# Two modulation batches moved from the state space projections into the first four state space groups

### Which function is being tuned?

```python
c_act = jax.nn.silu(c)
mod = (c_act @ w_mod[l] + b_mod[l])[:, None, :]          # 2048 -> 6 * 2048
sh1, sc1, g1, sh2, sc2, g2 = jnp.split(mod, 6, axis=-1)
h = rmsnorm(x, norm1_w[l]) * (1.0 + sc1) + sh1
x = x + g1 * mixer(h, ...)      # projections, attention, conv + SSD in 8 groups, ssm_proj, ...
h = rmsnorm(x, norm2_w[l]) * (1.0 + sc2) + sh2
x = x + g2 * swiglu(h, ...)
```

### Which lines change?

Batches 12 and 13, eight pieces, leave `sp0`; two of them ride in each of groups 0 to 3, at DVE's steps j = 6 and 7. They get a buffer of their own, `mraw_s`, a ring of one piece, loaded behind chunks j = 8 and j = 9 of each group, and accumulators of their own, `macs`. Batches 14 to 17 are dealt anew: two to `sp0` and two to `sp1`, eight pieces each at every 1.5 chunks in place of twelve at every chunk. Batch 12 is summed by PE in group 2 and batch 13 in `sp0`. A new entry of `MWAIT` holds SP before the load of chunk `ssm0`+4 until the last transposed step sizes are out (`dt_ev`), since `mraw_s` overlays buffers of the attention.

```diff
+        mraw_s = sb("mraw_s", [P, 1, 4, 512], W + 32768)
+        macs = [sb(f"macs{n}", [P, 512], W + 45056 + 2048 * n) for n in range(2)]
...
-        MSTAGES = [(0, 12, mraw_a, 4), (12, 15, mraw_b, 4), (15, 18, mraw_b, 4), (18, 20, mraw_w, 2), (20, 24, mraw_c, 2)]
-        MACC = {n: (macc, macp)[n % 2] for n in range(24)}
+        MSTAGES = [(0, 12, mraw_a, 4), (12, 14, mraw_s, 1), (14, 16, mraw_b, 4), (16, 18, mraw_b, 4), (18, 20, mraw_w, 2), (20, 24, mraw_c, 2)]
+        MACC = {n: (macs if n in (12, 13) else (macc, macp))[n % 2] for n in range(24)}
         MPIECE = {}
-        for n0, c0, k, per in ((8, C0["qkv"] + 2, 16, 1.4), (12, C0["sp0"] + 4, 12, 1), (15, C0["sp1"] + 4, 12, 1), (18, C0["ga"] + 2, 4, 3),
+        for n0, c0, k, per in ((8, C0["qkv"] + 2, 16, 1.4), (12, C0["ssm0"] + 8, 2, 1), (12.5, C0["ssm0"] + 18, 2, 1), (13, C0["ssm0"] + 28, 2, 1),
+                               (13.5, C0["ssm0"] + 38, 2, 1), (14, C0["sp0"] + 4, 8, 1.5), (16, C0["sp1"] + 4, 8, 1.5), (18, C0["ga"] + 2, 4, 3),
                                (19, C0["wo"] + 2, 4, 2), (20, C0["fi"] + 4, 16, 4)):
             for i in range(k):
                 MPIECE.setdefault(c0 + int(i * per), []).append(int(4 * n0) + i)
-        MWAIT = {C0["sp0"] + 3: (grp, 5), C0["sp1"] + 3: (grp, 9), C0["fi"] + 3: (used, 2 * C0["fi"])}
+        MWAIT = {C0["ssm0"] + 3: (dt_ev, 1), C0["sp0"] + 3: (grp, 5), C0["sp1"] + 3: (grp, 9), C0["fi"] + 3: (used, 2 * C0["fi"])}
...
+        MLAST[13] = C0["sp0"] + 2
+        MSUM = {c + 1: n for n, c in MLAST.items() if n != 12}
+        MDONE = {c + 2: n for n, c in MLAST.items() if n != 12}
...
+                        if g == 2:
+                            mod_block(12, pw[:, 0, 400:404])
...
+                        if g == 2:
+                            mod_finish(12, pw[:, 0, 400:404])
...
                     if 5 <= j < 9:
                         stepped(j - 5)
+                    ride(C0[ph] + 10 * gg + j + 20 * i)
```

More of the change, by code:

```diff
@@ L375, in first_and_second_block @@
                 MPIECE.setdefault(c0 + int(i * per), []).append(int(4 * n0) + i)
-        MWAIT = {C0["sp0"] + 3: (grp, 5), C0["sp1"] + 3: (grp, 9), C0["fi"] + 3: (used, 2 * C0["fi"])}
+        MWAIT = {C0["ssm0"] + 3: (dt_ev, 1), C0["sp0"] + 3: (grp, 5), C0["sp1"] + 3: (grp, 9), C0["fi"] + 3: (used, 2 * C0["fi"])}
         MDVE = {c - 2: ms for c, ms in MPIECE.items()}
         MLAST = {m // 4: c for c, ms in MDVE.items() for m in ms if m % 4 == 3}
-        MSUM = {c + 1: n for n, c in MLAST.items()}
-        MDONE = {c + 2: n for n, c in MLAST.items()}
+        MLAST[13] = C0["sp0"] + 2
+        MSUM = {c + 1: n for n, c in MLAST.items() if n != 12}
+        MDONE = {c + 2: n for n, c in MLAST.items() if n != 12}
         MBY, _d = [], 0
@@ L535, in triple, with mod_block @@
                             mm.then_inc(used, 2)
-            def mod_block(n):
+            def mod_block(n, o=pw[:, 5, 0:4]):
                 pe.wait_ge(macc_ok, n + 1)
@@ L542, in mod_block @@
                 for j in range(4):
-                    mm = pe.matmul(pw[:, 5, j:j + 1], MACC[n][:, j * P:(j + 1) * P], ones[:, 0:1], start=True, stop=True)
+                    mm = pe.matmul(o[:, j:j + 1], MACC[n][:, j * P:(j + 1) * P], ones[:, 0:1], start=True, stop=True)
                 mm.then_inc(mod_mm, 1)
@@ L798, in _ @@
                 eight(f"sp{h}", ys, j0=3)
-                pe.wait_ge(mod_ok, 15 + 3 * h)
+                pe.wait_ge(mod_ok, 16 + 2 * h)
             for c in range(4):
@@ L1259, in _ @@
                 if h:
-                    act.wait_ge(mod_ok, 15)
+                    act.wait_ge(mod_ok, 16)
                 for i in range(0, 2):
@@ L1616, in mod_half, with mod_finish @@
                 dve.tensor_tensor(MACC[n][:, :], pw[:, 0, :], acc[:, :], ALU.add).then_inc(macc_ok, 1)
-            def mod_finish(n):
+            def mod_finish(n, o=pw[:, 5, 0:4]):
                 dve.wait_ge(mod_mm, n + 1)
                 b = MORDER[n]
-                dve.tensor_tensor(modT[:, 4 * b:4 * b + 4], pw[:, 5, 0:4], C("bmod", 4 * b, 4), ALU.add).then_inc(mod_ok, 1)
+                dve.tensor_tensor(modT[:, 4 * b:4 * b + 4], o, C("bmod", 4 * b, 4), ALU.add).then_inc(mod_ok, 1)
             def ride(c):
```

### What did one profiled run look like?

The page is one execution under the profiler, slowest core; times in us unless marked ns, Lnnn a source line. Parts: engine busy times, 40 slices in busy tenths (PEclk is TensorE's granted clock), DMA queues, the critical chain, the costliest instruction groups (busy, mean ns, idle before and its releaser), DMA issues.

```text
span 3401.7 us, 53696 instructions
## 1 busy us (share of the span) xinstructions
PE 3246.4 (95%) x22863; PEld 3001.9 (88%) x22863; DVE 2329.5 (68%) x2777; ACT 1465.0 (43%) x1484; POOL 0.2 (0%) x4
## 2 busy tenths in 40 slices
PE   6899999999999999799999999798999999999999
PEld 4788999989998898688888888698989999999988
DVE  6787467778777887677776555678755586555666
ACT  3233566635564343333333333354456444534333
POOL 0000000000000000000000000000000000000000
PEclk9999999999999999899999999898999999999999
DMA  8787545466455766466665555544543444445554
GB/s 344 310 309 267 202 173 183 178 247 245 177 183 208 265 258 237 177 229 235 234 220 187 180 187 187 185 147 145 202 148 137 153 169 149 159 176 200 209 186 161
DMA packets 105667, 693.12 MB, mean 204 GB/s; under 512 B 10991, under 2 KB 14127, under 8 KB 31188
## 3 DMA queue, kind: packets, MB, share of 16 engines
q1 hardware_dynamic: 97776, 655.30, 52.6%
q10 hardware_dynamic: 7652, 34.37, 2.7%
HBM read 679.05 MB, written 13.72 MB: 204 GB/s over the span
## 4 chain that ended last, share of the span: by engine, by line
PE 81%; DVE 9%; DVEq 3%; issue 2%; DMA 2%; ACT 2%; ACTq 0%; SPq 0%
PE accp L492 22%; PE accp L497 13%; PE accp L498 13%; PE accp L499 13%; PE accp L493 11%; DVE wlo L1524 2%; DVEq L1591 1%; PE accp L495 1%; DMA raw<-w 1%; DVE hrec L1563 1%; DVE macp L1589 1%; PE pw L553 1%; ACT whi L1048 1%; DVE macc L1589 1%; PE pw L960 1%
## 5 line engine op out<-in xcount | busy, mean ns | idle before, releaser
L1524 DVE TENSOR_TENSOR wlo<-raw,whi 128x2048 fp32r<-128x2048 f32 (+1 forms) x544 | 1200.1, 2210 | 504.8 <-ACT whi L1048 500.6
L1048 ACT ACTIVATE whi<-raw 128x2048 fp32r<-128x2048 f32 (+1 forms) x544 | 1003.1, 1847 | 680.5 <-DMA raw<-w 610.8
L497 PE MATMUL accp<-act,whi 128*128 128x256 f32 x3744 | 1084.7, 290 | 16.9 <-DVE wlo L1524 8.6
L498 PE MATMUL accp<-act,whi 128*128 128x256 f32 x3744 | 1065.0, 284 | 0.0
L499 PE MATMUL accp<-act,wlo 128*128 128x256 f32 x3744 | 1065.0, 284 | 0.0
L497 PEld LDWEIGHTS accp<-act,whi 128*128 128x128 f32 x3744 | 723.2, 193 | 26.4 <-ACT gl L1058 9.7
L498 PEld LDWEIGHTS accp<-act,whi 128*128 128x128 f32 x3744 | 723.1, 193 | 5.7 <-issue 5.3
L499 PEld LDWEIGHTS accp<-act,wlo 128*128 128x128 f32 x3744 | 722.8, 193 | 0.0
L492 PE MATMUL accp<-act,whi 128*128 128x512 f32 x1890 | 674.1, 399 | 4.3 <-ACT tf L1058 4.3
L493 PE MATMUL accp<-act,wlo 128*128 128x256 f32 x2016 | 546.8, 281 | 0.0
L492 PEld LDWEIGHTS accp<-act,whi 128*128 128x128 f32 x1890 | 356.6, 189 | 85.3 <-ACT tf L1058 4.5
(11 more groups left out here) (478 smaller groups left out, 3922.2 us busy)
## 6 DMA issues: line engine op xcount, KB each, us to landing
raw<-w SPq DMA_DIRECT2D x480, 1024.0 KB, 4.8
raw<-w SPq DMA_DIRECT2D x64, 704.0 KB, 4.0
mraw_a<-wm SPq DMA_DIRECT2D x38, 1024.0 KB, 8.8
mraw_b<-wm SPq DMA_DIRECT2D x24, 1024.0 KB, 8.8
mraw_c<-wm SPq DMA_DIRECT2D x16, 1024.0 KB, 6.9
mraw_x<-wm SPq DMA_DIRECT2D x10, 1024.0 KB, 14.0
acb<-ac_d ACTq DMA_DIRECT2D x8, 1024.0 KB, 4.7
mraw_w<-wm SPq DMA_DIRECT2D x8, 1024.0 KB, 6.9
```

Of the source, the lines that this page charges most:

```text
L497: pe.matmul(acc[:, 0:S], wh, x2[:, 0, :], start=first, stop=False)
L498: pe.matmul(acc[:, 0:S], wh, x2[:, 1, :], start=False, stop=False)
L1048: act.activation(whi[:, c % 4, 0:k, :], raw[:, c % 4, 0:k, :], ACT.Copy).then_inc(hi_done, 1)
L1524: dve.tensor_tensor(wlo[:, c % 4, 0:k, :], raw[:, c % 4, 0:k, :], whi[:, c % 4, 0:k, :].bitcast(F32), ALU.subtract).then_inc(lo_done, 1)
```

### What were the times without the change?

| | |
|---|---|
| median of 3 runs | 3403.04 us (3400.49 to 3403.2) |
| the profiled execution | 3403.46 us |
| its span, first to last instruction | 3401.7 us |
| PE busy | 3246.4 us (95%) |
| PE weight loads busy | 3001.9 us (88%) |
| DVE busy | 2329.5 us (68%) |
| ACT busy | 1465.0 us (43%) |
| mean granted TensorE clock | 0.980 of full speed |

### What was predicted before the run?

The prediction took PE to bound the kernel except where it stops for DVE. Stops 31.8 plus clock 9.6 less a net gain of 4.3 gave +37.1 us, hence 3440 us, with 3428 to 3453 us for eight in ten.

### Did it help?

New time over old: 1.0108, so slower.

The changed kernel takes 3441.98 us (median of 4 runs, 3440.46 to 3445.4), the kernel before 3403.12 (4 runs, 3400.49 to 3412.75): a ratio of 1.0108 with an interval of 1.0088 to 1.0127, so 1.1% slower. The forecast was 3440. The profiled execution took 3440.46 us with a span of 3438.7, 37.0 more than before.

A forecast was written before the change was run, and what follows sets the result against it.

The forecast's parts named there:

- stops at the state product: Groups 0 to 3: PE waits for `xdd`, 7.5 us in group 0 and 8.1 in each other, 31.8 us in all.
- clock after them: After the four state-product stops, PE restarts at half clock, losing 2.4 us each, 9.6 us in all.
- `mod_block` of batch 12 in group 2: In group 2, batch 12's sum stands on a PE without idle time and costs 0.9 us.
- `sp0`: From chunk 5 to the end of `sp0`, fewer pieces leave the pace to PE, a gain of 2.0 us.
- `sp1`: From chunk 5 to the end of `sp1`, fewer pieces leave the pace to PE, a gain of 3.2 us.
- the same shape: Groups 2 and 3 were taken to behave like group 1, each with a stop of 8.1 us.
- the first rival: Also the hidden delay: the ring and DVE's idle time in `ssm0` cover the late load; 3399 us, chance 0.05.
- only DVE's own work counts: Rival, groups 0 to 3: transfers never make DVE wait, its added 6.4 us remain; 17.4 us of stops, 3426 us, chance 0.05.
- Loads out of order: Rival, groups 0 to 3: three loads share bandwidth evenly, so the chunk lands with the last; 3451 us, chance 0.12.
- opening stops: Before chunk 5 of `sp0` and `sp1`: PE's stops of 4.38 and 4.37 us stay, tied to pieces at steps j = 2 and 3.

The follow-up runs named there:

- second buffer: Against the changed kernel, the ring for the moved pieces gets two buffers in place of one; 3426.33 us, ratio 1.0044 to the kernel before.
- hold alone: Against the changed kernel, loads and SP's wait stay but DVE skips the products of batches 12 and 13; 3431.19 us, ratio 1.0058 to the kernel before.
- edit to the projections: Against the changed kernel, pieces of batches 14 to 17 start two chunks later and stand closer; 3433.35 us, ratio 1.0081 to the kernel before.

### Why was the prediction right?

The sum was +37.1 us on a profiled execution; A + B gives +34.05 and the span +37.0. Some 3 us of the agreement are the scatter of the stretches outside the change, and luck.

| term | predicted | measured |
|---|---|---|
| stops at the state product | 31.8 | 30.0 |
| clock after them | 9.6 (7.2 to 11) | 8.75 |
| `mod_block` of batch 12 in group 2 | 0.9 | 0.9 |
| `sp0` | -2.0 | -1.4 |
| `sp1` | -3.2 | -4.15 |
| sum | 37.1 | 34.1 |

The clock's term is what a group takes from the restart to the next state product beyond the 64.81 us of the earlier trace rows (565.94 - 501.13), with group 2's `mod_block` taken off, and for group 3 the same up to the end of `sp0`'s chunk 0 (25.71 us before). The 0.9 us of that `mod_block` are read where no stop is near: without the pieces the way from group 1's state product to group 2's takes 65.71 us (570.02 to 635.73).

**The stops.** The mechanism held step by step: SP's issue within 0.1 us of the first piece's end; the second piece alone at the head, 4.7 us (taken: 4.9); the chunk second in line, 6.8 (6.9); DVE's wait of 1.20 us for `hi` (1.1). From the start of the first piece to the state product group 1 took 584.40 - 568.47 = 15.9 us, predicted 574.0 - 557.92 = 16.1. The second buffer and the hold alone show that both waits named were real and ran side by side. Group 0 was 0.3 us longer than predicted: its chunk took 8.17 us to land and not 6.9, and its first piece began earlier.

Group 2 does not have "the same shape": its stop was 6.63 us in place of 8.1. Its first piece opens a batch:

```profile
643.17 0.47 DVE L1593 TENSOR_SCALAR macs<-mraw_s,cact 128x512 f32<-128x512 f32 x1
```

It began 9.1 us before PE came to the state product (658.89 - 6.63 = 652.27), in group 1 8.2 (568.47 and 576.66), and its first instruction took 0.47 us in place of 0.74. The 0.9 us are `mod_block`, which holds PE up but not DVE: with the pieces left out and `mod_block` in place, DVE's `xdt` of step 6 starts 9.3 us ahead of the product in group 2 and 8.4 in groups 1 and 3; in the kernel before, where group 2 has no `mod_block`, it is 8.0 there. So the sum charged `mod_block` once as a price and left the same 0.9 us in the stop that it shortens.

One reason in the prediction is wrong, though the number held. It says that the `xdt` ahead of the first piece had waited for PE's transpose and is paced by it. In group 1 of the kernel before, DVE's last wait ahead of this `xdt` (557.59) and the transpose that it takes up were:

```profile
545.50 0.41 DVE L1834 TENSOR_SCALAR cv<-ub,cst 128x256 f32<-128x256 f32 x1 [2.01 <-ACT ub L1058]
...
548.03 0.38 PE L735 MATMUL pw<-cst,xs 128*128 128x128 f32 x2
```

The transpose had been there for 9 us; DVE had worked without a pause since 545.50. What sets the first piece's place is DVE's own list, and the first rival is refuted by the stops and not by that argument.

**The rivals.** The hidden delay (3399 us) fell with the first stop. That only DVE's own work counts (3426 us) isn't this kernel, but it is the kernel with the second buffer: 15.6 us of stops, where the rival had 17.4, and A + B 17.1 above before, where the rival had 22. That its time, 3426.33 us, is the rival's figure is luck, since the kernel before took 3409.94 beside it. Loads out of order (3451 us): by the Trainium skill's DMA: Bandwidth & Descriptors, "Queues, rings and completion order", completion isn't first in, first out for one issuing engine. The trace doesn't show it here: in group 1 the piece and the chunk behind it, issued 0.4 us apart, landed 4.7 and 6.8 us after their issue, and ACT had the third load, for its `hi` at 581.48, 2.5 us after the second. The order of landing was that of issue, here and in the other three groups.

**The clock.** Each of the four stops paid. In group 0 the granted clock stood at 0.50 for the first 2 us after the restart, at 0.63 over the next 2, then at 1.00. TensorE: Matmul & The Clock Gate, "HAM oscillation", of the Trainium skill has the price due again at each restart behind a stop that is long enough, and for these four the trace agrees. Per group it was 1.9 to 2.4 us, where I took 2.4 each. The price is what PE loses while the clock is still at 0.50 after its restart: in windows of 8 us from the four restarts the granted clock is 0.78, 0.74, 0.70 and 0.70, so 1.8, 2.1, 2.4 and 2.4 us are lost. The prediction's sentence that the clock stood at 0.50 over the first chunk behind the stop at 1097.3 us says more than its row: the row covers 2 us, and a loss of 2.7 us is 5.4 us at half speed, of the chunk's 8.4.

**The projections.** The give-back was 0.6 us smaller in `sp0` and 1 us larger in `sp1` than worked out, with no PE wait after chunk 5 in either. The part worked out, from the last matmul of chunk 5 to that of the phase, came out as predicted: 57.94 us in both phases of the changed kernel against 59.96 and 61.24 before, 2.0 and 3.3 less. The misses lie at chunk 5 itself, behind the opening stop: from the restart to chunk 5's last matmul it took 7.49 us in `sp0` (7.05 before) and 7.06 in `sp1` (7.96 before). The stops hardly differ (4.58 and 4.38, 4.37 and 4.37), so this is the clock's price, which the prediction took to be the same before and after: in windows of 8 us from these restarts the granted clock is 0.72 in `sp0` (0.79 before) and 0.79 in `sp1` (0.65 before). That the opening stops stay, and that they hang on the pieces at j = 2 and 3, was right in both parts: they stayed, and moving these pieces took them away.

### What carries over to other kernels?

Idle time of an engine in a phase can be of no use ahead of the instruction that the bounding engine waits for: with two buffers, the same 26 us of products cost 15.6 us of stops ahead of `xdd` and none behind it. (Behind `xdd` with a ring of one was not tried.) A load that waits for its buffer held every load behind it in the same list, so the ring of one turned a prefetch into a chain from consumer to load to consumer; look at what is queued behind the wait, not only at the load that waits. Work that is taken out of a phase gives back only what its limiting wait lets go: here ten of the fifteen us to be had hung on which steps of the opening the remaining pieces stood at.

### What was unexpected of the hardware?

- The clock's price did not follow the length of the stop. After stops of 7 to 8 us it was 1.9 to 2.4 us; with the second buffer, after stops of 3.3 to 4.5 us, it was 0.25 to 2.7 us. Two of those stops were of one length, 3.32 us in group 0 and 3.29 in group 2, and the state product behind each took 1.13 us. The windows of 8 us from these two restarts:

```profile
510.70:518.70 8.00, 8.00 (x49) 7.52 (x50) 2.15 (x1) 0.60 (x1) 0.00 (x0) 0.79 0.10 40
...
653.43:661.43 8.00, 8.00 (x69) 7.39 (x71) 2.15 (x1) 1.69 (x3) 0.00 (x0) 1.00 0.19 57
```

  In group 2 the clock did not fall at all (the 0.25 us there are not the clock's). In group 0 it still read 1.00 from 510 to 512 us and then 0.51 from 512 to 514, so it fell behind the restart, when PE was at work again, and 1.7 us went. What decides between the two stays open.
- In the changed kernel the chunk behind the second piece landed after 8.2 us in group 0 and after 6.8 to 6.9 in groups 1 to 3, with the same list ahead of it. With the edit to the projections, which leaves this list as it is, group 0's took 7.1 us. The cause is open.
- Executions scatter ahead of the change: PE came to group 0's state product between 501.1 and 507.4 us in nine executions whose kernels differ up to there only in SP's wait for `dt_ev` and in group 0's pieces. The spread, 6.3 us or 0.2% of the time, is alone enough to hide 5 us in a whole time.
